# Reordering the loads ahead of the index scores of the sample requests

## The diff under test

`w_in` is loaded in three sets by columns, 8 row blocks each. The first set (columns 1440 to 2280) holds what the projections `g3` and `g4` read, the keys, values, index queries and index weights. The input of S is loaded ahead of it. The first ten pieces of the index keys follow in ten homes of their own (four before). The other two sets (16 pieces), the constants, the product `wcomb` (its transposes and products now through two banks), the rest of the projection of S and the padding have targets beside the scores. Until the stream begins, scores, transposes and projections share six PSUM banks, 2 to 7 (three before). The transposed index keys are copied out of PSUM by ScalarE and VectorE in turn (ScalarE alone before), and their bf16 form has four homes (two before). The load of the first cache piece no longer waits for the last index key. The arithmetic is unchanged. `target` times of the scores, the bisection and tile 0 are set earlier. The core of the diff:

```diff
+NKIF = 10
...
-    cf = [sb("cf%d" % j, [128, 1664], F32)[:] for j in range(2)] + [sc[:, 384:2048], sc[:, 2432:4096]]
+    cf = [sb("cf%d" % j, [128, 1664], F32)[:] for j in range(3)] + [sc[:, 2432:4096]]
+    kif_t = sb("kif", [128, 4, 4, 64], F32)
...
-    kib = [KT[:, 14 + j, :, :].rearrange("p a (b c) -> p a b c", b=2) for j in range(2)]
+    kib = [KT[:, 12 + j, :, :].rearrange("p a (b c) -> p a b c", b=2) for j in range(4)]
...
-    kif = [cf[0][:, 0:256], cf[0][:, 256:512], cf[0][:, 512:768], cf[0][:, 768:1024]]
-    kif = [k.rearrange("p (a b) -> p a b", a=4) for k in kif]
+    kif = [kif_t[:, j, :, :] for j in range(4)] + [cf[2][:, 256 * j:256 * j + 256].rearrange("p (a b) -> p a b", a=4) for j in range(6)]
...
-    bank_of, bank_prev, bank_had = {}, {}, {5: None, 6: None, 7: None}
+    bank_of, bank_prev, bank_had = {}, {}, {b: None for b in range(2, 8)}
...
     target = {}
-    spread(target, 0.0, 3.0, *one(*[("c", n, S) for n in ("x0", "x1", "x2")]))
-    place_proj(target, S, 3.0, 35.0, None)
+    for en, name in (("ACT", "x0"), ("DVE", "x1"), ("POOL", "x1"), ("DVE", "x2")):
+        finished[(en, ("c", name, S))] = 0.0
+    place_proj(target, S, 0.0, 6.0, None, ("hT", "g3", "g4", "qi"))
+    place_proj(target, S, 28.0, 56.0, None, ("g0", "g1", "g2", "g5", "kT", "ql0", "ql1", "qpe", "qb", "qp"))
+    target[("wqs",)] = 4.0
+    target[("pad",)] = 10.0
+    spread(target, 5.0, 18.0, *one(*[("wcA", q) for q in range(6)] + [("wcB", q) for q in range(4)]))
     for c in range(9):
-        t0 = 30.0 + 8.0 * c
+        t0 = 6.0 + 6.5 * c
         if c < 8:
             for b in range(4):
-                target[("kidx", c, b)] = t0 - 8.0 + 2.0 * b
+                target[("kidx", c, b)] = t0 - 10.0 + 1.6 * b
         for h in range(8):
             for m, kind in enumerate("DRA"):
-                target[(kind, S, c, h)] = t0 + h + m
-    spread(target, 20.0, 90.0, *one(*[("wout", k) for k in range(8)] + [("bias", 0), ("bias", 1)]))
-    target[("x", 0)] = 20.0
-    target[("load", 0)] = target[("load", 1)] = 120.0
-    spread(target, 90.0, 95.0, *one(*[("c", n, 0) for n in ("x0", "x1", "x2")]))
-    place_bisect(target, S, 100.0, 180.0)
-    place_proj(target, 0, 100.0, 180.0, 1)
+                target[(kind, S, c, h)] = t0 + 0.8 * (h + m)
+    for k in range(8, 24):
+        target[("ldw", k)] = 1.8 * (k - 8)
+        target[("cvw", k)] = 5.0 + 1.8 * (k - 8)
+    target[("consts",)] = 36.0
+    target[("wuv",)] = 20.0
+    spread(target, 64.0, 115.0, *one(*[("wout", k) for k in range(8)] + [("bias", 0), ("bias", 1)]))
+    target[("x", 0)] = 45.0
+    target[("load", 0)] = 50.0
+    target[("load", 1)] = target[("load", 2)] = 118.0
+    spread(target, 60.0, 64.0, *one(*[("c", n, 0) for n in ("x0", "x1", "x2")]))
+    place_bisect(target, S, 66.0, 140.0)
+    place_proj(target, 0, 67.0, 140.0, 1)
     plan(target)
...
+    for b in (2, 3, 4):
+        del bank_had[b]
...
-    wq = [XB[0][:], XB[1][:]]
-    uqT = mb[0:64, 0:4096].bitcast(F32).rearrange("p (h j) -> p h j", h=8)
-    ukT = KT[0:64, 0:4, :, :].rearrange("p a b c -> p (a b c)").bitcast(F32).rearrange("p (h c) -> p h c", h=8)
-
-    def pe_setup(pe):
-        e = pe.e
...
+    as_f32 = lambda ap: ap.rearrange("p a b c -> p (a b c)").bitcast(F32)
+    WST = [as_f32(KT[:, 4:8, :, :]), as_f32(KT[:, 8:12, :, :]), sc[:, 1024:2048], sc[:, 0:1024], mb[:, 0:2048].bitcast(F32),
+           mb[:, 2048:4096].bitcast(F32), sc[:, 2048:3072], sc[:, 3072:4096]]
+    W_SETS = [[(1440, 1696, 1440, 1.0), (1696, 2208, 1768, 0.125), (2208, 2280, 1696, 1.0)], [(0, 928, 0, 1.0)],
+              [(928, 1440, 928, 0.125), (2280, 2792, 2280, 1.0)]]
...
+    def convert_w(en, k):
+
+        e, kc = en.e, k % 8
+        chain = "pool_set" if k % 2 else "dve_set"
+        en.wait_ge(*at("ld_w", k))
+        segs, c0 = W_SETS[k // 8], 0
+        for n, (a, b, d, f) in enumerate(segs):
+            e.tensor_scalar(out=w_in_b[:, kc, d:d + b - a], in0=WST[W_SLOT[k]][:, c0:c0 + b - a], scalar1=normg_t[:, kc:kc + 1], scalar2=f,
+                            op0=ALU.mult, op1=ALU.mult).then_inc(sig(chain, "cv", k) if n == len(segs) - 1 else sig(chain), 1)
+            c0 += b - a
 
...
+    def dve_kidx(ve, c, b):
+        if c >= 2:
+            ve.wait_ge(*at("ps_idx", (S, c - 2, 7)))
+        elif c == 1:
+            ve.wait_ge(*at("cv", 4))
+        ve.wait_ge(*at("ps_kidx", c, b))
+        ve.e.tensor_copy(out=kic[c % 2][:, b, :], in_=w_bankb("kidx", (c, b))[:, 0:512]).then_inc(sig("dve_idx", "kic", c, b), 1)
+
...
     def sp_setup(sp):
         e = sp.e
         for (o, i) in [(normg_t[:], d_normg), (qng_t[:], d_qng)]:
-            e.dma_start(out=o, in_=i).then_inc(sig("ld_small", by=16), 16)
+            e.dma_start(out=o, in_=i).then_inc(sig("ld_smallw", "smallw", by=16), 16)
+        e.dma_start(out=xb("x", S), in_=xs).then_inc(sig("ld_xb%d" % (x_no[("x", S)] % 3), "ld_x", S, by=16), 16)
+        for k in range(6):
+            sp_ldw(sp, k)
+        for n in range(4):
+            sp_kif(sp, n)
+        for k in range(6, 8):
+            sp_ldw(sp, k)
         e.dma_start(out=wq[0][:, 0:768], in_=d_wuq[0:128, :]).then_inc(sig("ld_wq0", by=16), 16)
         e.dma_start(out=wq[0][:, 768:1024], in_=d_wuk[:, 0:256]).then_inc(sig("ld_wq0", "ld_wq", 0, by=16), 16)
         e.dma_start(out=wq[1][:, 0:768], in_=d_wuq[128:256, :]).then_inc(sig("ld_wq1", by=16), 16)
         e.dma_start(out=wq[1][:, 768:1024], in_=d_wuk[:, 256:512]).then_inc(sig("ld_wq1", "ld_wq", 1, by=16), 16)
+        for n in range(4, NKIF):
+            sp_kif(sp, n)
+        for (o, i) in [(kvng_bc[:], d_kvng), (cos_s[:], d_coss), (sin_s[:], d_sins)]:
+            e.dma_start(out=o, in_=i).then_inc(sig("ld_smalls", "smalls", by=16), 16)
         e.dma_start(out=XB[2][:, 0:512], in_=d_wuv).then_inc(sig("ld_xb2", "ld_wuv", by=16), 16)
-        for (o, i) in [(kvng_bc[:], d_kvng), (fng_bc[:], d_fng), (cfs[:], d_cfar), (cos_s[:], d_coss), (sin_s[:], d_sins),
+
+    def sp_consts(sp):
+        for (o, i) in [(fng_bc[:], d_fng), (cfs[:], d_cfar),
                        (cos_p[:], d_cosp.rearrange("(t p) r -> p t r", p=128)), (sin_p[:], d_sinp.rearrange("(t p) r -> p t r", p=128))]:
-            e.dma_start(out=o, in_=i).then_inc(sig("ld_small", "smallc", by=16), 16)
-        for k in range(24):
-            if k >= 6:
-                sp.wait_ge(*at("cv", k - 6))
-            kc, ci = k // 3, k % 3
-            c0, c1 = W_COLS[ci]
-            e.dma_start(out=WST[k % 6][:, 0:c1 - c0], in_=d_win[kc * 128:(kc + 1) * 128, c0:c1]).then_inc(sig("ld_w%d" % (k % 6), "ld_w", k, by=16), 16)
-
-        sp.wait_ge(*at("ps_ukT", 1))
-        sp.wait_ge(*at("wq_scaled"))
-        e.dma_start(out=xb("x", S), in_=xs).then_inc(sig("ld_xb%d" % (x_no[("x", S)] % 3), "ld_x", S, by=16), 16)
-        sp.wait_ge(*at("cv", 22))
-        for n in range(4):
-            sp_kif(sp, n)
+            sp.e.dma_start(out=o, in_=i).then_inc(sig("ld_small", "smallc", by=16), 16)
+
+    def sp_ldw(sp, k):
+        kc, c0 = k % 8, 0
+        if w_before(k) is not None:
+            sp.wait_ge(*at("cv", w_before(k)))
+        elif W_SLOT[k] >= 6:
+            sp.wait_ge(*at("ps_wcomb", 3))
+        for (a, b) in [(1440, 2280)] if k < 8 else [(0, 928)] if k < 16 else [(928, 1440), (2280, 2792)]:
+            sp.e.dma_start(out=WST[W_SLOT[k]][:, c0:c0 + b - a], in_=d_win[kc * 128:(kc + 1) * 128, a:b]).then_inc(
+                sig("ld_w%d" % W_SLOT[k], "ld_w", k, by=16), 16)
+            c0 += b - a
 
     def sp_kif(sp, n):
 
         c, b = divmod(n, 4)
-        if n >= 4:
-            sp.wait_ge(*at("kib", n - 4))
+        if n >= NKIF:
+            sp.wait_ge(*at("kib", n - NKIF))
         src = c_kidx[b, c * 512:(c + 1) * 512, :]
         src = src.rearrange("(p k) d -> p k d", k=4) if c < 7 else src.rearrange("(k p) d -> p k d", p=128)
-        sp.e.dma_start(out=kif[n % 4], in_=src).then_inc(sig("ld_kif%d" % (n % 4), "ld_kif", n, by=16), 16)
+        sp.e.dma_start(out=kif[n % NKIF], in_=src).then_inc(sig("ld_kif%d" % (n % NKIF), "ld_kif", n, by=16), 16)
 
     def sp_kidx(sp, c, b):
-        if 4 * c + b + 4 < 32:
-            sp_kif(sp, 4 * c + b + 4)
...
 
     def sp_wout(sp, k):
         if k == 0:
-            sp.wait_ge(*at("cv", 23))
+            sp.wait_ge(*at("ps_wc_a", 5))
+            sp.wait_ge(*at("wq_scaled"))
...
         b, g = divmod(n, 8)
         if n == 0:
-            sp.wait_ge(*at("kib", 31))
+            sp.wait_ge(*at("ps_wc_a", 5))
+            sp.wait_ge(*at("wq_scaled"))
         elif n == 1:
             sp.wait_ge(*at("Bt_", 1))
-        elif n in (2, 3):
+        elif n == 2:
+            sp.wait_ge(*at("kib", 31))
+        elif n == 3:
             sp.wait_ge(*at("mb", S))
-        else:
+        elif n >= 4:
             sp.wait_ge(*at("cast", n - 4))
```

(47 more changed lines are left out.)

258 lines of the change are left out of this document (163 added, 95 removed).

## What the kernel has to compute

```python
h = rmsnorm(x, norm_g)
z = jnp.einsum('btd,de->bte', h, w_in)                    # w_in: 1024 x 2792
(c_q, c_kv, k_pe, gate_a, q_b, k_b, v_b, q_idx, k_idx, w_idx, gate_b) = jnp.split(z, offs, axis=-1)
q_lat = jnp.einsum('bthn,chn->bthc', q_nope, w_uk)        # group A: latent attention
...
# group B: the indexer scores every key, the top 256 are attended
dots = jnp.einsum('bthd,bsd->bths', q_idx, k_idx) * (IDX_DIM ** -0.5)
score = jnp.einsum('bths,bth->bts', jax.nn.relu(dots), w_idx)
_, sel = lax.top_k(score, n_top)                          # then attention over k[sel], v[sel]
...
x + jnp.einsum('bte,ed->btd', mix, w_out)
```

## The kernel as it stood

| what | value |
|---|---|
| time, median of 3 runs (lowest to highest) | 1341.51 us (1339.04 to 1410.52) |
| profiled execution, its own time | 1342.08 us |
| its span, slowest core (all cores) | 1340.5 us (1333.8 to 1340.5) |
| busy: TensorE, ScalarE, VectorE, GpSimd | 981.5, 972.4, 910.9, 318.5 us |
| mean granted TensorE clock, share of full | 0.895 |

### Its profile

The page is one execution under the profiler, slowest core; times in us unless marked ns, Lnnn a source line. Parts: engine busy times, 40 slices in busy tenths (PEclk is TensorE's granted clock), DMA queues, the critical chain, the costliest instruction groups (busy, mean ns, idle before and its releaser), DMA issues.

```text
span 1340.5 us, 27735 instructions; the slowest of 8 cores (1333.8 to 1340.5 us)
## 1 busy us (share of the span) xinstructions
PE 981.5 (73%) x7908; PEld 530.0 (40%) x7908; DVE 910.9 (68%) x2200; ACT 972.4 (73%) x1720; POOL 318.5 (24%) x768
## 2 busy tenths in 40 slices
PE   3066640089998978888789788788878888877775
PEld 3032220067775534444344344344444444433332
DVE  1545677733334677788888888888887888887531
ACT  2044757655555667768789789899989899897774
POOL 2374210044441132322222222212121112111100
PEclk9586555599999988889899899999999999999999
DMA  8833120087742120110110110101010001000000
GB/s 229 264 104 102 52 57 0 0 248 218 203 133 71 43 68 9 56 56 23 34 56 20 37 51 7 56 2 56 1 51 7 35 22 51 6 1 17 1 17 16
DMA packets 61715, 83.09 MB, mean 62 GB/s; under 512 B 19200, under 2 KB 39424, under 8 KB 61568
## 3 DMA queue, kind: packets, MB, share of 16 engines
q1 hardware_dynamic: 61568, 81.33, 19.9%
HBM read 68.15 MB, written 13.09 MB: 61 GB/s over the span
## 4 chain that ended last, share of the span: by engine, by line
PE 51%; ACT 18%; issue 13%; DVE 10%; DMA 3%; SPq 2%; POOL 1%; ACTq 0%; DVEq 0%; POOLq 0%
PE psx L786 9%; ACT sb_mb L1659 6%; ACT sb_P L1667 5%; PE psx L880 4%; PE psx L1029 4%; PE psx L982 3%; PE psx L984 3%; PE psx L972 3%; ACT sb_rr L1645 3%; PE psx L1036 3%; PE psx L973 3%; PE psx L901 3%; DMA sb_cf<-w_in 3%; DVE sb_sc L1327 2%; PE psx L1007 2%
## 5 line engine op out<-in xcount | busy, mean ns | idle before, releaser
L1667 ACT ACTIVATE sb_P<-psx 128x512 bf16<-128x512 f32 x676 | 418.0, 625 | 115.1 <-PE psx L958 58.6
L1388 DVE TENSOR_SCALAR_CACHE_REDUCE sb_mb<-sb_sc,sb_bis 128x1664 bf16<-128x1664 f32 (+13 forms) x159 | 243.6, 1533 | 73.7 <-POOL sb_bis L1781 70.7
L1645 ACT ACTIVATE sb_rr<-psx,sb_wabs 128x512 f32<-128x512 f32 (+4 forms) x376 | 251.6, 680 | 34.2 <-PE psx L910 16.1
L1327 DVE SCALAR_TENSOR_TENSOR sb_sc<-sb_rr,sb_wsgn,sb_sc 128x512 f32<-128x512 f32 (+4 forms) x329 | 227.6, 692 | 31.7 <-ACT sb_rr L1645 16.3
L1659 ACT ACTIVATE sb_mb<-sb_sc,sb_bis 128x2464 bf16<-128x2464 f32 (+14 forms) x145 | 212.7, 1467 | 44.0 <-DVE sb_bis L1407 34.5
L786 PE MATMUL psx<-sb_w_in_b,sb_hT 128*128 128x512 bf16 (+2 forms) x800 | 184.4, 377 | 15.4 <-DVE sb_sga L1232 3.6
L1029 PE MATMUL psx<-sb_KA_ckv,sb_P 128*128 128x129 bf16 x1088 | 105.9, 222 | 43.4 <-ACT sb_P L1667 39.6
L901 PE MATMUL psx<-sb_KT,sb_qiT 128*128 128x512 bf16 (+3 forms) x304 | 108.5, 359 | 21.9 <-ACT sb_rr L1645 17.1
L1029 PEld LDWEIGHTS psx<-sb_KA_ckv,sb_P 128*128 128x128 bf16 x1088 | 74.1, 98 | 116.6 <-issue 95.7
L786 PEld LDWEIGHTS psx<-sb_w_in_b,sb_hT 128*128 128x128 bf16 x800 | 77.0, 101 | 99.4 <-issue 37.8
L982 PE MATMUL psx<-sb_qbT,sb_KT 128*128 128x512 bf16 x272 | 107.2, 394 | 9.3 <-DVE sb_mb L1417 5.5
(11 more groups left out here) (236 smaller groups left out, 1852.7 us busy)
## 6 DMA issues: line engine op xcount, KB each, us to landing
sb_xb<-xp SPq DMA_DIRECT2D x32, 512.0 KB, 3.6
y_p<-sb_xb SPq DMA_DIRECT2D x16, 512.0 KB, 2.6
sb_sc<-w_in SPq DMA_DIRECT2D x12, 512.0 KB, 7.6
sb_cf<-c_kidx SPq DMA_DIRECT2D x32, 128.0 KB, 3.2
sb_cf<-c_ckv SPq DMA_DIRECT2D x16, 256.0 KB, 3.2
sb_cf<-c_k SPq DMA_DIRECT2D x16, 256.0 KB, 4.0
sb_cf<-c_v SPq DMA_DIRECT2D x16, 256.0 KB, 5.1
sb_sc<-c_ckv SPq DMA_DIRECT2D x16, 256.0 KB, 3.0
```

What stands on the lines that cost most here:

```text
L1327: e.scalar_tensor_tensor(out=dst, in0=rr[no % NRR][:, 0:n], scalar=wsgn[:, h:h + 1], in1=dst, op0=ALU.mult, op1=ALU.add).then_inc(sig("dve ...
L1388: e.tensor_scalar(out=t["mb"][:, 0:nd], in0=t["sc"][:, 0:nd], scalar1=bis[:, 0:1], scalar2=None, op0=ALU.is_ge, op1=ALU.add, accum_out=bis ...
L1645: e.activation(out=rr[no % NRR][:, 0:n], in_=w_bank("dot", key)[:, 0:n], func=AF.Relu, scale=wabs[:, h:h + 1]).then_inc(sig("act_idx", "rr ...
L1667: e.activation(out=Pt[no % 3][0:f["nk"], :], in_=bank(no % 2)[0:f["nk"], :], func=AF.Exp).then_inc(sig("act_att", "P", no), 1)
```

## On the chip

Change in run time: -3.1%.

| | before | changed |
|---|---|---|
| time, median | 1341.51 us (1339.04 to 1410.52, 3 runs) | 1300.94 us (1298.68 to 1302.69, 4 runs) |
| ratio to before, 95% interval | | 0.9689 (0.9655 to 0.9723) |
| profiled span, slowest core | 1340.5 us | 1300.0 us |
| busy: TensorE, ScalarE, VectorE, GpSimd | 981.5, 972.4, 910.9, 318.5 us | 992.8, 963.1, 910.8, 326.9 us |
| mean granted TensorE clock | 0.895 | 0.900 |

What follows compares the result with a forecast made beforehand. The prediction took a single chain up to the stream (w_in loads, scores, bisection, mask) as the bound. Scores ending near 127 instead of 192 us, with 74 and 1071 us unchanged, gave about 62 us off: 1280 us, range 1260 to 1306.

Steps and rivals of the forecast that it cites:

- What bounds the kernel here: Up to the stream, one chain of w_in loads, scores, bisection and mask; the 1071 us behind the mask stay.
- The start of the scores: Scores start without the whole of w_in: first score at about 32 us, some 50 us earlier.
- The length of the scores: Six banks and shared key copies tighten the scores from 110 to about 95 us, despite work sharing the in-order queues.
- The bisection: Between scores and stream: the 74 us from the statistics to the mask stay.
- The rival: Conversions awaiting pieces precede scores in VectorE's list, moved work stretches them: about 20 us remain, 1321 us; within 2%, chance 0.10.
- The sum: Whole kernel: scores end near 127 instead of 192 us, the rest stays; about 62 us off, 1280 us.

## Looking back

### Why the prediction was right in direction and too large in size

The main cause of the gain: the scores of the sample requests no longer wait for the whole of `w_in`, and so their first sum comes 58.9 us earlier (95.2 to 36.3 us, medians over the cores). When the projections that feed them were made to wait for all of `w_in` again, the kernel took 1331.6 us instead of 1300.9 us (0.9897 of before instead of 0.9689); the scheduler then put `wcomb`, `w_out` and the bias table ahead of the scores as well. The main cause of what is missing from the gain: the work that was ahead of the scores now stands among them in lists that each engine runs in order, and they take 110.5 us, where they took 95.3 us before and 75.5 us with all of that work ahead of them. Of these 35 us VectorE, which makes the sums, spends 9.5 us on the added work (73.7 us busy instead of 64.2) and 25.4 us idle (36.5 us instead of 11.1).

- **What bounds the kernel here: right, but for one link.** The prediction took the way to the stream for one chain of loads, scores, bisection and mask, and the part behind the mask for untouched. From mask to end it is 1072.0 us before and 1073.5 us after. It left out that between the last load of `w_in` and the input of the sample requests VectorE spent 54.3 to 70.7 us on constants and fills of padding.
- **The start of the scores: mechanism right in the main, mis-sized.** The prediction had the first score go from about 80 to 32 us, some 50 us earlier. It was 95.2 to 36.3 us, 58.9 us earlier. The 80 us were the edge of the stretch that was looked at, not the start of the scores: ScalarE's first step for them in the profiled core of before starts at 95.2 us. The early start is therefore worth more than was forecast. Up to 16.4 us of it may come not from the order of the loads but from VectorE's constants and fills, which the change also took out of the chain; this was not parted by a run.
- **The length of the scores: the step that failed.** The prediction said that six banks and shared copies would make the scores tighter, from 110 to 95 us, with the work put beside them already counted. From the true 95.3 us they grew to 110.5 us. The first half of the step is right: with all of `w_in` ahead the same scores took 75.5 us, 20 us less than before; with three banks instead of six they took 117.1 us. The second half, the price of the work beside them, was never worked out from a row; it is 110.5 - 75.5, or 35 us. Against the kernel before, VectorE has 15.6 us more work in the scores (58.1 to 73.7 us), and its idle time, which was to shrink, is the same (37.2 and 36.5 us): it waits less for ScalarE (9.8 us instead of 27.8) and stands in the hole and at loads instead.
- **The bisection: nearly right.** It was forecast at an unchanged 74 us and took 76.4 us, likely because part of the projection of the next tile runs beside it now (30 of its products on TensorE in the profiled core, none before).
- **The rival** (conversions whose pieces have not landed stand ahead of the scores in VectorE's list, and only 20 us remain, 1321 us) named the right mechanism with too large a price: the conversions do hold VectorE, but the scores did not wait for nearly all of `w_in`. The profiled core of the changed kernel shows 5.5 us of waits for `w_in`, 4.0 us for the bias table, and one hole of 9.5 us behind a load queue that issued nothing for 16.6 us.
- **The sum.** The forecast was 62 us less, 1280 us. The prediction's own terms do not give that: scores that end at 127 instead of 192 us are 65 us less, and 127 + 74 + 1071 is 1272 us. Measured: 58.9 us of start, less 15.2 us of scores, 2.3 us of bisection and 1.5 us behind the mask, 39.9 us; the profiled spans differ by 40.5 us. The predicted 1280 us was 21 us too low, and 1300.9 us lies near the upper edge of the range of 1260 to 1306 us.

What makes up the 35 us is shown in part. It is no single load or engine. The load queue stood still because the first cache piece, at its head, waited for a buffer, and the scheduler's table did not hold that wait. Putting it in closed the 9.5 us hole and left the time as it was (1303.9 us): VectorE then stood 8.0 us at a conversion and 8.6 us at the bias table. Moving half of the 16 pieces of `w_in` behind the scores shortened them by 4.8 us, all of it VectorE's work and none of its idle time, and lengthened the bisection by 6.0 us (1304.2 us). Cutting the loads of `w_out` to an eighth took 2.9 us off the scores, cutting its scaling on GpSimd 4.2 us, both 9.3 us (1292.0 us). Putting `w_out`, the bias table and the first cache piece behind the scores brought them to 94.2 us, with VectorE idle for 20.2 us instead of 36.5 (1295.8 us). Open stays how the rest, between 94.2 us and 75.5 us, divides among the transfers, the conversions and `wcomb`: with `w_out` gone from there, they were not parted by a run of their own.

### What to carry to other kernels

Take the start of a phase from its first instruction, never from the edge of the window that was queried: here 15 us of the sum hung on it. Read the chain between the last load and that instruction too: a set-up of 16.4 us stood in it. When loads are moved from ahead of a phase to beside it, the gain is the earlier start minus what the phase loses, and the second term has to be bounded from the busy time that the moved work adds to the engine that paces the phase, from that engine's idle time, and from every instruction that will stand ahead of it in an in-order list and wait for a transfer. A scheduler can only keep such instructions out of the way if it knows all of their waits and the true pace of the loads; closing one hold alone moved the wait to the next.

### What the runs showed of the hardware

**A conversion on VectorE stood through GpSimd's fills.** In the kernel in which the scheduler's table also holds the wait of the first cache piece, one scaling of a piece of `w_in` (128x928 elements, float32 to bf16) began 2.1 us later than in the changed kernel (medians over the cores), and in the profiled core it took 5.41 us instead of 0.99 us. The timelines of GpSimd and of VectorE in that kernel (start, length, instruction):

```profile
34.23 1.17 POOL L1861 CAST sb_KT<-sb_cf 128x512 bf16<-128x512 f32 x2
35.33 2.73 POOL L1811 MEMSET sb_qbT<- 128x1024 bf16 x3
38.01 1.85 POOL L1811 MEMSET sb_qpeT<- 128x1024 bf16 x2
39.80 1.01 POOL L1861 CAST sb_KT<-sb_cf 128x512 bf16<-128x512 f32 x1
```

```profile
34.94 5.41 DVE L1177 TENSOR_SCALAR sb_w_in_b<-sb_KT,sb_normg_t 128x928 bf16<-128x928 f32 x1 [2.99 <-DMA sb_KT<-w_in]
40.27 0.41 DVE L1243 COPY sb_mb<-psx 128x512 bf16<-128x512 bf16 x1
```

VectorE's scaling starts while GpSimd casts, and ends 0.5 us after the last of five fills that follow without a gap. In the changed kernel the same scaling was over (32.28 us, 0.99 us long) before the fills began at 33.69 us, and copies from PSUM ran beside them in 0.41 to 0.43 us. With the wait in the table seven of the eight cores had the long scaling (5.05 to 5.61 us) and their first sum between 41.4 and 43.4 us; the one without it (0.99 us) had it at 39.1 us. In the kernel with `w_out`, the bias table and the first cache piece behind the scores five cores had it (4.94 to 5.50 us, first sum 42.0 to 43.0 us) and three did not (0.85 to 1.00 us, 38.7 to 39.1 us). So some 3.5 of the 6 us by which these kernels start later go with the long scaling; the rest is there without it. That the fills are its cause is read from the timing on these 16 cores; no run moved the fills. The Trainium skill, page "SBUF — State Buffer", section "Who interferes with whom", says that VectorE and GpSimd share a pair of SBUF ports, which one of them gets for a whole instruction while the other is fully blocked, and that VectorE's `tensor_scalar`, which this scaling is, is among the instructions that can take part. The trace agrees with the blocking (5.41 us instead of 0.99 us); here the loser stood through a row of five instructions and not only one.

**A hole in the scores also cost TensorE its clock.** The stretches of the changed kernel around the hole are these (stretch, its length, then busy us and count of TensorE, its weight loads, VectorE, ScalarE and GpSimd, then granted clock, DMA share, GB/s):

```profile
20.00:44.00 24.00, 17.54 (x144) 12.06 (x144) 14.11 (x70) 11.68 (x21) 14.98 (x22) 1.00 0.54 163
44.00:51.00 7.00, 0.00 (x0) 0.00 (x0) 0.00 (x0) 0.19 (x1) 0.45 (x1) 0.62 0.87 242
51.00:65.00 14.00, 12.64 (x76) 8.31 (x77) 5.33 (x8) 6.78 (x11) 11.18 (x12) 0.50 1.02 309
```

The granted clock was 1.00 (2.4 GHz) before TensorE stood idle for 8.4 us, and 0.50 (1.2 GHz) in the 14 us after it, although TensorE was busy for 12.6 us of them. One quarter of the product `wcomb` took 1.13 us ahead of the hole and 2.07 us behind it, so the three that were left cost 2.8 us more on TensorE; whether the scores got longer by it is not shown. The Trainium skill, page "TensorE: Matmul & The Clock Gate", section "What's actually happening", says that the throttled clock is the default and activity releases it; the fall in the hole agrees.
